# History loads and state and value stores narrowed to the rows and columns of the result

**Profiler page.** One profiled execution on the slowest core, in us unless ns is written; L12 is line 12 of the kernel. 1 busy time (PEld: TensorE's weight loads), 2 busy tenths in 40 slices (PEclk: granted clock), 3 DMA queues, 4 the chain that ended last, 5 costly groups with the idle time before them and its releaser, 6 DMA issues.

```text
span 441.1 us, 7305 instructions; the slowest of 8 cores (439.2 to 441.1 us)
## 1 busy us (share of the span) xinstructions
PE 366.1 (83%) x2321; PEld 268.2 (61%) x2321; DVE 296.5 (67%) x413; ACT 243.1 (55%) x300; POOL 34.3 (8%) x90
## 2 busy tenths in 40 slices
PE   1384999987666999989999978957929999999992
PEld 0132679855435777768776355744617878878771
DVE  0426678775416887787886546756767789798854
ACT  1104572663306788787874235516335997888842
POOL 8630007300000000000000000000000000000000
PEclk9985999999956999999999758969986999999998
DMA  7999999999999999999999999999999999999981
GB/s 199 325 341 322 352 337 336 347 318 334 343 340 338 341 343 343 336 341 342 342 334 345 331 340 338 345 342 330 332 340 349 342 341 344 337 328 338 345 306 52
DMA packets 20847, 144.20 MB, mean 327 GB/s; under 512 B 2381, under 2 KB 2637, under 8 KB 3785
## 3 DMA queue, kind: packets, MB, share of 16 engines
q1 hardware_dynamic: 20442, 142.82, 95.7%
q0 software_dynamic: 224, 0.66, 0.4%
q10 hardware_dynamic: 144, 0.26, 0.2%
HBM read 142.54 MB, written 1.18 MB: 326 GB/s over the span
## 4 chain that ended last, share of the span: by engine, by line
DMA 84%; PE 6%; DVE 4%; issue 2%; SPq 2%; ACT 1%; DVEq 0%; ACTq 0%
DMA raw<-in_stream 84%; PE psum L611 4%; DVE w_lo L1033 2%; PE psum L626 1%; SPq L386 1%; ACT w_hi L814 1%; PE psum L534 0%; DVE h L1243 0%; SPq L392 0%; DVE xn L1178 0%; DVE ft_lo L1127 0%; PE psum L573 0%; ACT xn L1011 0%; ACT xn L1019 0%; DVE x L1143 0%
## 5 line engine op out<-in xcount | busy, mean ns | idle before, releaser
L1033 DVE TENSOR_TENSOR w_lo<-raw,w_hi 128x1024 fp32r<-128x1024 f32 x172 | 202.6, 1221 | 56.8 <-ACT w_hi L814 52.1
L814 ACT ACTIVATE w_hi<-raw 128x1024 fp32r<-128x1024 f32 x172 | 175.1, 1054 | 93.6 <-DMA raw<-in_stream 69.9
L611 PE MATMUL psum<-w_hi,h_hi 128*128 128x512 f32 x248 | 103.6, 418 | 28.4 <-DVE w_lo L1033 28.1
L611 PE MATMUL psum<-w_lo,h_hi 128*128 128x512 f32 x248 | 100.6, 405 | 0.0
L611 PE MATMUL psum<-w_hi,h_lo 128*128 128x512 f32 x248 | 100.3, 404 | 0.0
L534 PE MATMUL psum<-raw,cT 128*32 128x256 f32 x720 | 54.5, 443 | 28.8 <-DMA raw<-in_stream 28.8
L611 PEld LDWEIGHTS psum<-w_hi,h_hi 128*128 128x128 f32 x248 | 49.1, 198 | 47.8 <-issue 38.0
L534 PEld LDWEIGHTS psum<-raw,cT 128*32 128x32 f32 x720 | 23.7, 121 | 55.4 <-issue 47.1
L611 PEld LDWEIGHTS psum<-w_hi,h_lo 128*128 128x128 f32 x248 | 48.8, 197 | 11.0
L611 PEld LDWEIGHTS psum<-w_lo,h_hi 128*128 128x128 f32 x248 | 49.1, 198 | 9.7
L611 PE MATMUL psum<-w_hi,ft_hi 128*128 128x512 f32 x96 | 38.7, 403 | 3.5 <-DVE w_lo L1033 3.5
(11 more groups left out here) (137 smaller groups left out, 270.6 us busy)
## 6 DMA issues: line engine op xcount, KB each, us to landing
raw<-in_stream SPq DMA_DIRECT2D x133, 1024.0 KB, 9.3
raw<-in_stream SPq DMA_DIRECT2D x2, 512.0 KB, 8.8
x<-in_x SPq DMA_DIRECT2D x1, 512.0 KB, 8.9
ws_t<-in_ws_t SPq DMA_DIRECT2D x1, 512.0 KB, 26.7
w_pool<-in_w_pool SPq DMA_DIRECT2D x1, 256.0 KB, 23.1
out_y<-xn SPq DMA_DIRECT2D x1, 256.0 KB, 2.4
out_y<-xn ACTq DMA_DIRECT2D x1, 256.0 KB, 2.7
slot<-in_slot SPq DMA_DIRECT2D x1, 197.0 KB, 34.2
```

The costliest lines, as they stand in the source:

```text
L611: mm = nc.tensor.matmul(out[:, b, :], act[a][:, k0 + kk, :], w[c][:, piece * BANK:(piece + 1) * BANK], start=(first and kk == 0 and i == 0 ...
L814: sc.activation(w_hi[:, (2 * s + half) % HALVES, :], raw[:, n % RING, half * D:(half + 1) * D], ACT.Copy)\
L1033: dv.tensor_tensor(w_lo[:, buf, :], raw[:, n % RING, half * D:(half + 1) * D], w_hi[:, buf, :].bitcast(F32), ALU.subtract).then_inc(lo_rea ...
```

**Timings so far.**

- time, median of 3 runs: 442.77 us (442.71 to 454.84)
- profiled execution, span of its slowest core: 441.1 us (439.2 to 441.1 over the 8 cores)
- PE, DVE, ACT, POOL busy: 366.1, 296.5, 243.1, 34.3 us
- DMA packets: 20847, 144.20 MB, mean 327 GB/s
- of them on the software queue (GpSimd's): 224 packets, 0.66 MB
- packets under 512 B: 2381

**Task.**

```python
def even_mixer(h, conv_hist, pool_hist, ...):       # layer 0
    z = h @ w_in
    a = z[..., :D_A] * sigmoid(z[..., D_A:2 * D_A])
    a_ext = concatenate([conv_hist, a])              # 30 rows of history, 512 columns
    p_ext = concatenate([pool_hist, z[..., 2 * D_A:]])   # 15 rows of history, 512 columns
    ...
    return out, a_ext[:, -30:], p_ext[:, -15:]       # the new states are results

def odd_mixer(h, ...):                               # layer 1
    v = layernorm((h @ w_in)[..., D_C:], g_v, b_v)   # the 4 rows of each sample sequence are a result
    ...
# results: y_prompt, y_sample, new_conv_prompt, new_pool_prompt,
#          new_conv_sample, new_pool_sample, new_v_sample
```

**Modification.** The history is stored in memory as 32 rows and loaded into rows 2 to 33 of `hist`, in place of 48 rows into rows 0 to 47. The two stores of `hist` (48 and 32 rows of 1024 columns) become five: rows 0 to 3 in full, and for each of two ends 32 rows of the 512 convolution columns and 16 rows of the 512 pooling columns. The store of `v` (48 rows) becomes two of 4 rows. The waits count the new numbers of transfers.

```diff
-LOADED, TAIL = 48, 32
+PAST, PAST_TO = 2, 34
+CONV_ROWS, POOL_ROWS = 32, 16
...
             sp.wait_ge(zeroed, 2)
-            sp.dma_start(hist[0:LOADED, :], I["hist"]).then_inc(hist_loaded, 16)
+            sp.dma_start(hist[PAST:PAST_TO, :], I["hist"]).then_inc(hist_loaded, 16)
...
-            sp.wait_ge(state_stored, 16 * 3)
-            sp.wait_ge(v_stored, 16)
+            sp.wait_ge(state_stored, 16 * 6)
+            sp.wait_ge(v_stored, 16 * 2)
...
             pool.wait_ge(tok_ready, 4)
-            g.dma_start(O["state"][0:LOADED, :], hist[0:LOADED, :]).then_inc(state_stored, 16)
-            g.dma_start(O["state"][LOADED:LOADED + TAIL, :], hist[P - TAIL:P, :]).then_inc(state_stored, 16)
+            g.dma_start(O["first"], hist[0:SEQ_S, :]).then_inc(state_stored, 16)
+            for i, end in enumerate((USED, P)):
+                g.dma_start(O["conv"][i], hist[end - CONV_ROWS:end, 0:DA]).then_inc(state_stored, 16)
+                g.dma_start(O["pool"][i], hist[end - POOL_ROWS:end, DA:D]).then_inc(state_stored, 16)
             g.dma_start(O["state_halo"], hist_halo[:, :, :]).then_inc(state_stored, 16)
...
             pool.wait_ge(v_ready, 1)
-            g.dma_start(O["v"], v[0:LOADED, :]).then_inc(v_stored, 16)
+            for i, row in enumerate((0, SECOND)):
+                g.dma_start(O["v"][i], v[row:row + SEQ_S, :]).then_inc(v_stored, 16)
...
-                            act.wait_ge(state_stored, 16 * 3)
+                            act.wait_ge(state_stored, 16 * 6)
...
-            dve.wait_ge(v_stored, 16)
+            dve.wait_ge(v_stored, 16 * 2)
```

More of the change, by code:

```diff
@@ L1387, in build_program @@
     ins = {"stream": [len(ORDER), P, PITCH], "early": [P, E_ALL], "x": [P, D], "x_halo": [HALO, D], "slot": [P, C_ALL],
-           "rows": [1, 3, D], "hist": [LOADED, D],
+           "rows": [1, 3, D], "hist": [PAST_TO - PAST, D],
            "gate_bias": [GROUPS, COND, 4, GW], "w_pool": [P, AT, P], "ws_t": [P, HEADS, P]}
-    outs = {"y": [P, D], "state": [LOADED + TAIL, D], "state_halo": [P, 2, P], "v": [LOADED, D]}
+    outs = {"y": [P, D], "first": [SEQ_S, D], "conv": [2, CONV_ROWS, DA], "pool": [2, POOL_ROWS, DA],
+            "state_halo": [P, 2, P], "v": [SEQS, SEQ_S, D]}
     I = {n: nc.dram_tensor(f"in_{n}", s, F32, kind="ExternalInput").ap() for n, s in ins.items()}
@@ L1491 @@
         rows_bias = np.ascontiguousarray(gate_bias)
-        hist, hist_halo = np.zeros((LOADED, D), f32), np.zeros((HALO, D), f32)
+        hist, hist_halo = np.zeros((PAST_TO - PAST, D), f32), np.zeros((HALO, D), f32)
         slot = slot_constants(core)
@@ L1510 @@
             hist_halo[HALO - PHIST:, DA:] = w["state_pool"][0, s0]
-            hist[SECOND - HIST:SECOND, 0:DA] = w["state_conv"][0, s0 + 1]
-            hist[SECOND - PHIST:SECOND, DA:] = w["state_pool"][0, s0 + 1]
+            hist[PAST_TO - PAST - HIST:, 0:DA] = w["state_conv"][0, s0 + 1]
+            hist[PAST_TO - PAST - PHIST:, DA:] = w["state_pool"][0, s0 + 1]
             c_rows[0:SEQS] = w["c_sample"][s0:s0 + SEQS]
@@ L1526 @@
     y_prompt = np.concatenate([res[c]["out_y"] for c in range(PROMPT_CORES)])[None]
-    last = res[PROMPT_CORES - 1]["out_state"]
-    new_conv_prompt = last[None, None, LOADED + TAIL - HIST:, 0:DA]
-    new_pool_prompt = last[None, None, LOADED + TAIL - PHIST:, DA:]
+    last = res[PROMPT_CORES - 1]
+    new_conv_prompt = last["out_conv"][1][None, None, CONV_ROWS - HIST:]
+    new_pool_prompt = last["out_pool"][1][None, None, POOL_ROWS - PHIST:]
     y_sample, new_v, new_conv, new_pool = [], [], [], []
@@ L1532 @@
         state_halo = res[c]["out_state_halo"].reshape(GROUPS, HALO, 2, P).transpose(1, 2, 0, 3).reshape(HALO, D)
-        state = np.concatenate([state_halo, res[c]["out_state"][0:USED]])
-        for at in (0, SECOND):
+        state = np.concatenate([state_halo, res[c]["out_first"]])
+        new_conv += [state[HALO + SEQ_S - HIST:, 0:DA], res[c]["out_conv"][0][CONV_ROWS - HIST:]]
+        new_pool += [state[HALO + SEQ_S - PHIST:, DA:], res[c]["out_pool"][0][POOL_ROWS - PHIST:]]
+        for i, at in enumerate((0, SECOND)):
             y_sample.append(res[c]["out_y"][at:at + SEQ_S])
-            new_v.append(res[c]["out_v"][at:at + SEQ_S])
-            end = HALO + at + SEQ_S
-            new_conv.append(state[end - HIST:end, 0:DA])
-            new_pool.append(state[end - PHIST:end, DA:])
+            new_v.append(res[c]["out_v"][i])
     return (y_prompt, np.stack(y_sample), new_conv_prompt, new_pool_prompt, np.stack(new_conv)[None],
```

**After the run.** Change in run time: -0.22%.

| | before | after |
|---|---|---|
| time, median of 10 runs | 442.82 us | 441.73 us (441.1 to 442.64) |
| ratio, 95% interval | | 0.9978 (0.997 to 0.9986) |
| profiled execution, span of its slowest core | 441.1 us | 440.2 us (437.2 to 440.2 over the cores) |
| DMA packets, bytes | 20847, 144.20 MB | 20879, 143.86 MB |
| POOL busy | 34.3 us | 36.9 us |

A forecast was written before the change was run, and what follows sets the result against it. The prediction took the stream of weights to bound the kernel: 442.8 us, less 1.0 for 336 KB fewer bytes, plus 0.1 for added transfers, gives about 441.9 us, between 440.9 and 443.1; within 2% had chance 0.98.

The forecast's parts named there:

- The stream bounds the kernel: Whole kernel: the weight stream's transfers are 84% of the last-ending chain, engines 0.99 to 1.00 busy before the tail.
- 336 KB less are worth 1.0 us: History load, state stores and store of values: 64 + 112 + 160 KB less, 1.0 us at 339 GB/s, off the end.
- The stretch of the state stores keeps its loss of 0.4 us: Where states are stored: 332 against 339 GB/s over 20 us loses 0.4 us; smaller transfers keep about that loss.
- The four added transfers cost 0.1 to 0.2 us: GpSimd's queue: four more transfers with small ending packets, estimated at 0.1 to 0.2 us; GpSimd has time for them.
- The feared other side: Stores and load beside the stream: short transfers load engines unevenly or cost more than their bytes; about 443.2 us.
- The tail is computation and untouched: After the stream's last block: the tail is computation, and the change leaves it as it was.

**Why the prediction was right, and which term of it was off.**

The prediction was 441.9 us, faster by 1.0 us less 0.1 for the added transfers, since the stream of weights sets the end and every byte beside it pushes the last block back. Measured was 441.73 us, a ratio of 0.9978 (0.997 to 0.9986), 1.0 us less. The main cause of the gain is the 0.344 MB, of 144.20 MB, that the DMA engines no longer carry. What shows it: 1.016 MB more in the same number of stores cost 3.4 us, leaving out a further 0.508 MB gave 3.4 us more, and 30 more transfers of the same bytes left the time where it was, to about 1 us.

That the forecast came within 0.2 us is in part luck. The measured gain is known only as 0.6 to 1.3 us, and by the prices that the traces of the experiments show the same sum gives 1.4 us for the bytes less 0.05 for the transfers, about 441.4 us, which lies further off than the forecast.

**The stream bounds the kernel.** Right. Two loads of 512 KB more, which nothing needs until long after they land, took 2.8 us more; two stores widened from 16 to 512 KB took 3.4 us more; on a chip where the stream's last full block ends 1.5% later the changed kernel is 1.5% slower. What carries this is the engines' busy share, 0.99 to 1.00 from 100 to 200 us at 338 to 340 GB/s on all eight cores. An earlier landing of the narrower stores is not the cause: in the kernel before, the stores of the states landed by 87 us and the first ReLU that waits for them began at 154 us; the store of `v` landed by 300 us and was waited for at 436 us. The Trainium skill says the same of GpSimd's stores beside SyncE's loads (DMA: Bandwidth & Descriptors, "Issuing engines are not separate DMA queues"): transfers from any engine run on the same 16 DMA engines. The traces agree: with 1.05 MB in place of 0.03 on GpSimd's queue, the stream's went from 9.91 to 8.81 MB in the same 30 us.

**336 KB less are worth 1.0 us.** Right within the interval, but the price per byte was taken as the same for all, 339 GB/s, 2.95 us per MB. In the stretch where they ran, added loads measured 3.3 us per MB (1.049 MB, 3.4 us) and added stores 4.1 us per MB (1.016 MB, 4.2 us); the stream's own packets were 4% slower beside the stores. By these prices the change is worth 0.279 x 4.1 + 0.066 x 3.3 = 1.4 us, an estimate that lies just above the measured interval's 1.3. By the end of the stream's last full block loads and stores had cost the same, 4.2 us per MB, which gives 1.4 us too. With all these stores and the load left out, 0.508 MB, the kernel took 3.4 us less (2.1 to 4.6), not the 1.5 that the one price gives; its trace shows 1.9 us, near the 2.0 of the local prices (0.377 x 4.1 + 0.131 x 3.3). So the gain was sized low if anything, and the excess of this last run's time is not explained.

**The stretch of the state stores keeps its loss of 0.4 us.** The prediction read it from 332 against 339 GB/s on one core and expected narrower stores to keep it. They did: the mean rate of the eight cores from 80 to 100 us was 331.5 GB/s before and 329.9 after. The stretch itself became only 0.14 +-0.14 us shorter on this chip, where its 0.115 MB are worth 0.34 us; on the two slower chips the narrower state stores were worth 0.6 +-0.2 us. So the share of the states in the gain is shown, and its size is not.

**The four added transfers cost 0.1 to 0.2 us.** This is the term that was mis-sized. 30 more transfers of the same bytes left the time where it was (0.9982 of the kernel before, as without them) and cost 0.4 us in the stretch where they ran: 0.013 us each, 0.05 us for four. The Trainium skill advises to coalesce many small transfers, as under 64 KB one pays mostly overhead (the same page, "Rules for kernel authors"). The traces agree for the landing of one transfer, where the size hardly counts (5.6 us for 16 KB, 6.2 for 64 KB, 6.9 for 192 KB). For what a transfer takes from a stream that keeps the engines full the measurement decides: 0.013 us is what about 4 KB take at 339 GB/s, so there a transfer of 16 KB already pays mostly for its bytes (an estimate from the 1 KB stores; stores of other sizes were not cut up).

**The feared other side** was that short rows load the engines unevenly or cost each engine more than their bytes, so that the stream gains nothing and the time is 443.2 us. It did not come about: the time fell by 1.0 us, and the stretch of the stores of `v`, now two of 4 rows, became 0.53 us shorter for 0.48 us of bytes. That a transfer is dear is refuted by the 30 added ones. That the load is even is not shown: each store of 4 rows went as 4 packets of 4 KB, and only the added one-row stores of 1 KB were divided into 16 packets.

**The tail is computation and untouched.** Right in its length: from the issue of the last block to the end it is 18.6 us before and after (medians of the cores). The reading behind it was incomplete. The prediction took the stream as the only limit from the slowest core's chain of waits, 84% transfers and 6% TensorE. On other cores of the same execution TensorE had up to 33% of the chain and led the last stretch; there it needs 2.8 us for a block and the stream 3.1. No loss of the gain from this was seen: leaving out a further 0.508 MB still brought more than its bytes take, 3.4 us against 1.5.

**What to carry to other kernels.**

When the DMA engines are full from start to end, as here, cost a change of side traffic by its bytes at the stream's rate, whichever queue carries it and however long before the end. Here the rate gives 3.0 us per MB; by the kernels' times 1 MB more cost 2.7 us as loads and 3.3 as stores, each to about 1 us, and by the traces 3.3 to 4.2. A cut into more transfers cost next to nothing (0.013 us each), while bytes that nobody reads cost in full. To measure such a price below half a per cent, multiply the suspect (1 MB in place of 0.16, 32 transfers in place of 2), look at the stretch of the stream where it runs, and then check that the end of the stream moved by as much. Read the chain of waits of more than the slowest core before calling one engine the limit.

**What was not expected of the hardware.**

- In the stretch where it ran, a stored MB took more from the load stream than a loaded MB, 4.1 against 3.3 us, although its own packets took less of the engines (2.6 against 3.4 us): the stream's packets went from 3.00 to 3.11 us per MB beside the stores, and stayed at 3.01 to 3.05 with and without the loads. One execution each, at different places of the stream; at the end of block 133 both had cost about the same, 4.3 and 4.5 us. Why the packets slow down was not tried.
- The rate of the same stream was 339 to 340 GB/s over 100 to 200 us in the first measurements and 331 to 334 on the two later chips, 1.5 to 2.6% lower, and the kernel's time 1.4% longer.
